# Plain products for the first four jobs of each feed-forward block, deferred normalisation, and chunks of 4, 3 and 4 quads

**Profile.** One profiled execution on the slowest core, in us unless ns is written; L12 is line 12 of the kernel. 1 busy time (PEld: TensorE's weight loads), 2 busy tenths in 40 slices (PEclk: granted clock), 3 DMA queues, 4 the chain that ended last, 5 costly groups with the idle time before them and its releaser, 6 DMA issues.

```text
span 1342.8 us, 25505 instructions
## 1 busy us (share of the span) xinstructions
PE 1270.2 (95%) x10321; PEld 1227.7 (91%) x10321; DVE 945.4 (70%) x1338; ACT 625.9 (47%) x984; POOL 216.7 (16%) x200
## 2 busy tenths in 40 slices
PE   5799999999988999999999999999689999999987
PEld 4799999999988999998898899888689999999987
DVE  4788878887885267576866535533868878887886
ACT  4455545555554143326533623312545545554554
POOL 2122222322210000002111000101032222222220
PEclk7899999999988999998999999999899999999988
DMA  8488888888745223325055673533288888888852
GB/s 199 95 170 174 167 179 170 179 177 171 142 83 127 79 79 80 80 79 142 14 127 166 223 238 126 210 132 89 42 187 166 174 173 176 173 179 177 162 120 73
DMA packets 314998, 191.34 MB, mean 142 GB/s; under 512 B 10966, under 2 KB 303040, under 8 KB 314884
## 3 DMA queue, kind: packets, MB, share of 16 engines
q1 hardware_dynamic: 237296, 127.71, 33.2%
q0 software_dynamic: 77424, 61.88, 27.1%
q10 hardware_dynamic: 164, 0.16, 0.0%
HBM read 181.82 MB, written 7.88 MB: 141 GB/s over the span
## 4 chain that ended last, share of the span: by engine, by line
PE 80%; DVE 11%; issue 3%; ACT 2%; DMA 2%; SPq 1%; POOL 0%; DVEq 0%; ACTq 0%
PE ps L2117 77%; DMA slots<-in_ffn_w_up 2%; DVE ring_w L1274 2%; DVE xf L1294 1%; PE ps L2578 1%; DVE xs_lo L1303 1%; ACT ring_w L811 1%; PE ps L2687 1%; DVE lv_qk L1580 0%; ACT w_hi L752 0%; DVE w_lo L1240 0%; DVE acc L1251 0%; DVE hf L1380 0%; DVE hs_lo L1398 0%; DVE xf L1315 0%
## 5 line engine op out<-in xcount | busy, mean ns | idle before, releaser
L2117 PE MATMUL ps<-xs_hi,ring_w 128*128 128x272 f32 x2464 | 474.7, 292 | 18.0 <-issue 7.9
L2117 PEld LDWEIGHTS ps<-xs_hi,ring_w 128*128 128x128 f32 x2464 | 393.0, 191 | 20.2 <-issue 12.9
L1274 DVE TENSOR_TENSOR ring_w<-slots,ring_w 128x1024 fp32r<-128x1024 f32 (+3 forms) x274 | 288.4, 1054 | 120.4 <-ACT ring_w L811 120.0
L2117 PE MATMUL ps<-xs_lo,ring_w 128*128 128x272 f32 x1232 | 360.3, 292 | 0.0
L811 ACT ACTIVATE ring_w<-slots 128x1024 fp32r<-128x1024 f32 (+3 forms) x274 | 251.3, 924 | 198.0 <-DVE slots L1282 96.7
L2117 PE MATMUL ps<-hs_hi,ring_w 128*128 128x272 f32 x1232 | 239.9, 294 | 16.7 <-DVE hs_lo L1398 8.3
L2117 PEld LDWEIGHTS ps<-xs_lo,ring_w 128*128 128x128 f32 x1232 | 235.3, 191 | 0.0
L2117 PEld LDWEIGHTS ps<-hs_hi,ring_w 128*128 128x128 f32 x1232 | 197.2, 192 | 20.0 <-issue 10.0
L2117 PE MATMUL ps<-hs_lo,ring_w 128*128 128x272 f32 x616 | 180.5, 293 | 0.0
L2117 PE MATMUL ps<-xn_hi,w_hi 128*128 128x272 f32 x736 | 156.8, 293 | 1.9 <-DVE w_lo L1240 1.9
L2117 PE MATMUL ps<-xn_hi,w_lo 128*128 128x272 f32 x736 | 154.7, 290 | 0.0
(11 more groups left out here) (377 smaller groups left out, 1568.0 us busy)
## 6 DMA issues: line engine op xcount, KB each, us to landing
slots<-in_ffn_w_gate SPq DMA_DIRECT2D x110, 256.0 KB, 3.4
slots<-in_ffn_w_up SPq DMA_DIRECT2D x110, 256.0 KB, 3.4
slots<-in_ffn_w_down SPq DMA_DIRECT2D x80, 256.0 KB, 3.3
raw<-in_w_in SPq DMA_DIRECT2D x30, 512.0 KB, 3.8
slots<-in_ffn_w_gate POOLq DMA_DIRECT2D x44, 256.0 KB, 5.7
slots<-in_ffn_w_up POOLq DMA_DIRECT2D x44, 256.0 KB, 5.6
slots<-in_ffn_w_down POOLq DMA_DIRECT2D x32, 256.0 KB, 5.5
slots<-in_ffn_w_down SPq DMA_DIRECT2D x40, 192.0 KB, 2.8
```

Source lines behind the costliest of these rows:

```text
L1274: dve.tensor_tensor(ring_part(g, 1), sources(g), ring_part(g, 0).bitcast(F32), ALU.subtract)\
L2117: return pe.matmul(out, lhsT, rhs, start=start, stop=stop, skip_group_check=onto)
```

**Timings so far.**

| what | value |
|---|---|
| time, median of 3 runs | 1351.17 us (1346.67 to 1351.22) |
| profiled execution, its own time | 1344.57 us |
| its span in the profile | 1342.8 us |
| TensorE matmul busy | 1270.2 us, 95% |
| VectorE busy | 945.4 us, 70% |
| ScalarE busy | 625.9 us, 47% |
| mean granted TensorE clock | 0.971 |

**Task.**

```python
def _layer(x, mem_k, mem_v, C0, n0, m0, S0, w):
    ...
    x = x + 0.5 * _swiglu(_rmsnorm(x, w['ffn1_norm_g']), w['ffn1_w_gate'], w['ffn1_w_up'], w['ffn1_w_down'])
    ...
    x = x + o @ w['xattn_w_o']
    x = x + 0.5 * _swiglu(_rmsnorm(x, w['ffn2_norm_g']), w['ffn2_w_gate'], w['ffn2_w_up'], w['ffn2_w_down'])
    return x, C.astype(C0.dtype), n.astype(n0.dtype), m.astype(m0.dtype), S.astype(S0.dtype)
```

**Modification.** In each block the first four jobs (`N_PLAIN`) are computed plainly: four quadrants of the weights (`W11`, `W21`, `W12`, `W22`), each against both halves of the tokens, 96 matmuls a job. Their input is `xe`, x times the gain without `rinv`; `rinv` is multiplied in when the gate is evicted, and again after the silu, ahead of the product with up. The norm's own matmuls stand behind the first two products of a block, and the matmuls of `spin` that stood ahead of it are gone. The input sums for the seven products are made during the plain jobs, one group of partitions (`j`) at a time. The plain jobs have no loads that add. The chunks hold 4, 3 and 4 quads where they held 4, 4 and 3. `hs_hi` and `hs_lo` become one tile `hs`, and the waits are renumbered.

The core of the diff:

```diff
-        P1, P2, P3, P4, P5, P6, P7 = range(7)
-        ENTRY = (P1, P2, P5, P6, P7, P4, P3)
-        X_ORDER = (1, 3, 4, 6, 5, 7, 2)
+        P1, P2, P3, P4, P5, P6, P7, W11, W12, W21, W22 = range(11)
+        N_PLAIN = 4
...
-        CHUNKS = ((0, 4), (8, 4), (16, 3))
+        CHUNKS = ((0, 4), (8, 3), (14, 4))
...
-            for p_ in ENTRY:
-                SEQ += [(N_JOB * n, p_), (N_JOB * n + 1, p_)]
-            pairs = [(k, k + 1) for k in range(base_, base_ + 14, 2)]
-            for J in range(N_JOB * n + 2, N_JOB * (n + 1)):
+            for J in range(N_JOB * n, N_JOB * n + N_PLAIN):
+                SEQ += [(J, W11), (J, W21), (J, W12), (J, W22)]
+            pairs = [(k, k + 1) for k in range(base_, base_ + 4 * N_PLAIN, 2)]
+            for J in range(N_JOB * n + N_PLAIN, N_JOB * (n + 1)):
...
+                if plain(J):
+                    for q, (m, h), name in ((0, (0, 0), "main"), (3, (1, 0), "main"), (1, (0, 1), "job"), (2, (1, 1), "job")):
+                        if J % N_JOB >= 2:
+                            sp.wait_ge(sem("prod_lo"), below(J - 2, {0: W11, 3: W21, 1: W12, 2: W22}[q]))
+                        sp.dma_start(block(q), src[m][:, h * nk:(h + 1) * nk, :]).then_inc(sem(f"{name}_in{J % 2}"), 16)
+                    return
...
+            split_hi(0)
+            act.wait_ge(sem("x_act"), NC)
+            act.wait_ge(sem("xs_made"), 1)
+            for d in range(5):
+                norm_hi(G_FFN1, d, sem("x_dve"), 0 if d < 4 else NC)
+            split_hi(1)
+            for d in range(5, ND):
+                norm_hi(G_FFN1, d, sem("x_dve"), NC)
+            for c in range(2, NC):
+                x_square(c)
             act.wait_ge(sem("xs_in"), 16)
             x_square(NC)
-            first_hi(0)
             norm_inverse(0, B_N1)
...
-            residual(U_XO, range(B_XO, B_XO + ND), 16, None, lambda k: None)
-            first_hi(1)
+            residual(U_XO, range(B_XO, B_XO + ND), 16, G_FFN2, lambda k: None)
+            split_hi(G_FIRST[1] + 1)
...
+            def plain_out(J, m):
+
+                b_ = x_bank(J) + 2 * m
+                dve.wait_ge(sem("prod_mm"), AT[J, (W12, W22)[m]] + 1)
+                if JOBS[J][0] == "gate":
+                    dve.tensor_tensor(two_of(gt, m), ps[:, b_:b_ + 2, 0:HT], rhalf, ALU.mult).then_inc(sem("tile_read"), 1)
+                else:
+                    dve.tensor_tensor(two_of(hf8, m), ps[:, b_:b_ + 2, 0:HT], two_of(gt, m), ALU.mult)\
+                       .then_inc(sem("h_made" if m else "tile_read"), 1)
+
+            def plain_scale(J):
+
+                dve.wait_ge(sem("silu_done"), SILU_NO[J][1])
+                g4 = gt[:, :, :].rearrange("p (m h) t -> p m h t", m=2)
+                link(dve.tensor_tensor(g4, g4, rhalf[:, 1::-1, :].unsqueeze(1).broadcast_to([128, 2, 2, HT]), ALU.mult))
...
+            def plain_product(i):
+
+                J, p_ = SEQ[i]
+                n, m, kh = JOBS[J][1], int(p_ in (W21, W22)), int(p_ in (W12, W22))
+                pe.wait_ge(sem("prod_lo"), GROUP_OF[i] + 1)
...
+                for j in range(4):
+                    cols_, d = slice(128 * j, 128 * j + 128), 4 * kh + j
+                    for q, (w, xe) in enumerate(((wh, xe_hi), (wl, xe_hi), (wh, xe_lo))):
+                        if J % N_JOB == 0 and q != 1:
+                            pe.wait_ge(XN_MADE[q // 2], 24 * n + d + 1)
+                        for half in range(2):
+                            ins = mm(ps[:, x_bank(J) + 2 * m + half, 0:HT], w[:, cols_], xe[:, d, half * HT:(half + 1) * HT],
+                                     kh == 0 and j == 0 and q == 0, kh == 1 and j == 3 and q == 2)
+                ins.then_inc(sem("prod_mm"), 1)
...
-            norm(0, B_N1)
-            pe.wait_ge(evac, 1)
-            spin(24, 7)
             for i in range(N_PROD):
-                product(i)
-            first_two(U_IN, B_IN, xn_hi, xn_lo, XN_MADE, 0, 1)
+                if i == 2:
+                    norm(0, B_N1)
+                if plain(SEQ[i][0]):
+                    plain_product(i)
+                else:
+                    product(i)
+            first_two(U_IN, B_IN, xn_hi, xn_lo, XN_MADE, 8, 1)
...
-            norm(3, B_N4)
-            pe.wait_ge(evac, B_N4 + 1)
-            spin(24, 7)
-
...
             for i in range(N_PROD, 2 * N_PROD):
+                if i == N_PROD + 2:
+                    norm(3, B_N4)
+                if plain(SEQ[i][0]):
+                    plain_product(i)
+                    continue
```

More of the change, by code:

```diff
@@ L139, in build @@
         own_head, p = at("own_head", [128, H * B], p)
-        p = AT_HS
+        p = AT_XN
         xp_nat, p = at("xp_nat", [128, NC, D], p)
@@ L145, in build @@
         x_junk, p = at("x_junk", [128, D], p)
-        xf, p = at("xf", [128, 8, 4, HT], p)
+        assert p <= AT_HS
+        xe_hi, p = at("xe_hi", [128, ND, T], AT_HS + 2 * 7 * HT * 4, F32R)
+        xe_lo, p = at("xe_lo", [128, ND, T], p, F32R)
+        xf8, p = at("xf8", [128, 8, HT], p)
         assert p <= AT_SLOTS
@@ L366, in build @@
                     SEQ += [(J, P1), (J - 1, P3)]
-                pairs += [(k,)] if J == N_JOB * n + 2 else [(k, k + 1)]
+                pairs += [(k,)] if J == N_JOB * n + N_PLAIN else [(k, k + 1)]
                 k = len(SEQ)
@@ L375, in build, with plain, nth, gate_of_quad @@
         AT = {jp: i for i, jp in enumerate(SEQ)}
-        assert N_JOB % 2 == 0 and N_PROD == 7 * N_JOB
-        RING_AT = (3, 0)
+        assert N_JOB % 2 == 0 and N_PROD == 7 * N_JOB - 3 * N_PLAIN
+        RING_AT = (0, 0)
         CHAIN = [k for k in range(len(SEQ)) if SEQ[k][1] in (P1, P6, P7)]
         CHAIN_NO = {SEQ[k]: q for q, k in enumerate(CHAIN)}
+        def plain(J):
+            return J % N_JOB < N_PLAIN
+        def nth(J):
+            return J // N_JOB * (N_JOB - N_PLAIN) + J % N_JOB - N_PLAIN + 1
+        N_NTH = N_JOB - N_PLAIN
+        TILE_NO, SILU_NO, q = {}, {}, 0
+        for J in range(2 * N_JOB):
+            for m in range(2):
+                if plain(J) and (JOBS[J][0], m) != ("up", 1):
+                    TILE_NO[J, m] = len(TILE_NO) + 1
+            if JOBS[J][0] == "gate":
+                SILU_NO[J] = (q + 1, q + (1 if plain(J) else 2))
+                q = SILU_NO[J][1]
+        def gate_of_quad(J):
+            return max(j for j in range(J + 1) if JOBS[j][0] == "gate" and JOBS[j][1:] == JOBS[J][1:])
         def half_size(J):
@@ L454, in adders_to @@
         def adders_to(J):
-            return sum(j[0] != "gate" for j in JOBS[:J + 1])
+            return sum(JOBS[j][0] != "gate" and not plain(j) for j in range(J + 1))
         def all_adders():
@@ L531, in load_job @@
                 sp.dma_start(block(0), src[0][:, 0:nk, :]).then_inc(sem(f"main_in{J % 2}"), 16)
-                if J % N_JOB >= 2:
+                if not plain(J - 2):
                     sp.wait_ge(sem("prod_lo"), below(J - 2, P3))
@@ L626, in add_on_load @@
                                    accum_op=ALU.add).then_inc(sem(f"sum_in{J % 2}"), 16)
-            for J in range(N_JOB):
+            for J in range(N_PLAIN, N_JOB):
                 add_on_load(J)
@@ L727, in _ @@
             load_cache(a["cache_mem_v"], 7, V_BUF[7])
-            for J in range(N_JOB, 2 * N_JOB):
+            for J in range(N_JOB + N_PLAIN, 2 * N_JOB):
                 add_on_load(J)
@@ L772, in norm_hi @@
                     act.wait_ge(ready, value)
-                act.activation(xn_hi[:, d, :], x[:, d, :], ACT.Copy, scale=gains[:, gain + d:gain + d + 1])\
+                dst = xe_hi if gain in (G_FFN1, G_FFN2) else xn_hi
+                act.activation(dst[:, d, :], x[:, d, :], ACT.Copy, scale=gains[:, gain + d:gain + d + 1])\
                    .then_inc(sem("xnh_done"), 1)
@@ L824, in product_done @@
                     act.wait_ge(sem("prod_mm"), k + 1)
[L825 to L828, removed]
+                    if nth(J) > 2 and p_ != P7:
+                        act.wait_ge(sem("fs_read"), nth(J) - 2)
+                    if nth(J) > 1 and p_ == P7:
+                        act.wait_ge(sem("c22_read"), nth(J) - 1)
                     act.activation(part_of(J, p_), ps[:, x_bank(J), 0:HT], ACT.Copy, scale=-1.0 if p_ == P7 else 1.0)\
@@ L855, in tile_done @@
                 if n == 0:
-                    norm_hi(G_MIX, d, sem("fs_read"), J + 1)
-                    square(d, x[:, d, :], sem("fs_read"), J + 1)
+                    norm_hi(G_MIX, d, sem("fs_read"), nth(J))
+                    square(d, x[:, d, :], sem("fs_read"), nth(J))
                 else:
-                    square(24 + d, x[:, d, :], sem("fs_read"), J + 1)
+                    square(24 + d, x[:, d, :], sem("fs_read"), nth(J))
             def kind_at(k, p_, kind):
                 return 0 <= k < 2 * N_PROD and SEQ[k][1] == p_ and JOBS[SEQ[k][0]][0] == kind
[L865 to L869, removed]
             def ffn(n):
-                first, end = N_PROD * n, N_PROD * (n + 1)
```

(139 more changed lines are left out.)

157 lines of the change are left out of this document (82 added, 75 removed).

**After the run.** The edit saved 3.8% of the run time.

The changed kernel took 1298.58 us (median of 4 runs, 1297.84 to 1300.23) where the kernel before took 1350.85 (1346.67 to 1351.22): a ratio of 0.9621, 95% interval 0.9600 to 0.9643. The forecast of 1318 us, with a range from 1305 to 1333, had the direction, but the gain was 52 us where it said 33.

What follows compares the result with a forecast made beforehand. TensorE was taken to bound the blocks, with waits at their entries. From 45 us gained came off 12 of added matmuls; with perhaps 1 gained in the tail and 1 or 2 taken back, 33 us, so 1318 us, range 1305 to 1333.

Steps and rivals of the forecast that it cites:

- The main cause: At the two feed-forward entries, where TensorE waits: plain products need only x times the gain; 45 us come off.
- The cost of the added matmuls: In the eight plain jobs of both blocks: 96 more matmuls, 12 us at 0.125 us each.
- The entries: Starts of both feed-forward blocks: a gain of 22 us at the first and 23 at the second.
- the reckoning of before: Old entries: first block as if begun at 44 us; second at 963, with 26 us lost after work ending near 937.
- perhaps 1 us: In the tail: the later chunk of four leaves more cover, a gain of perhaps 1 us.
- The 1 or 2 us to be taken back: The switch to seven products and VectorE's new evictions may take back 1 or 2 us of the gain.
- The base: The time of the kernel before, from which the 33 us gain was taken; the prediction itself does not state it.
- The rival: At both entries: weight loads and splits hold them in place, only added matmuls show, 1363 us; chance of slower 0.04.

Runs made afterwards that it cites:

- the first trace of before: The kernel before, unchanged, in its first traced execution: 1344.6 us.
- the third: The kernel before, unchanged, traced once more after two earlier traces: 1356.51 us, one execution.

**Why the prediction was right in direction and short in size.**

**The main cause was named, and is shown.** The gain comes from the two entries of the feed-forward blocks, where TensorE no longer waits for the norm, for normalised inputs, for their seven sums, and for the adding loads of weights. The first product of the first block started at 15.0 us where it had started at 34.2, and the second block followed the work ahead of it after 2.4 us where that had been 18.1. With the chunks put back to 4, 4 and 3 quads, so that only this part of the change was left, the kernel took 1308.35 us: 42.6 of the 52.3 us. Putting the norm back ahead of the first plain product, with a wait for `rinv`, cost 13.7 us; so the norm's place is the smaller part. The rest of what the entries gave, 29 us by subtraction and net of the added matmuls, is put to the plain product itself, whose inputs and weights are ready without sums: before, an adding load of weights landed at 26.3 and at 945.7 us, and VectorE's sums of weights and then its inputs stood behind it. The matmuls of `spin` that also went were not what held the entries: they ended 2.4 us ahead of the first block's first product, and in the second block 0.1 us behind the last input that it needs. The 13.7 us hold the new order of VectorE's work as well, so the split between the two parts is rough.

**The cost of the added matmuls was right.** The forecast charged 96 more matmuls at 0.125 us, 12 us. The pace of steady work after is the same, 319 in 40 us, and all 768 plain matmuls of `xe` are in the trace.

**The entries were sized short, by 6 us in the traces and 11 by the medians** (the other 5 are the base, below). The forecast took each block "as if begun" at the time from which steady work would have given the same count, and said 44 us before and 22 after for the first; for the second, 26 us lost before and 3 after. Counted in the traces (matmuls that read `ring_w`, the block's weights) at 40/319 us a matmul:

| as if begun | matmuls of the block, until | before | after | gain | forecast |
|---|---|---|---|---|---|
| first block | 263 and 474, until 80 us | 47.0 | 20.6 | 26.4 | 22 |
| second block | 350 and 753, until 1010 us | 966.1 | 915.6 | | |
| second block, less the end of the work ahead, at 935.9 before and 910.2 after | | 30.2 | 5.4 | 24.8 | 23 |

The step that failed is the reckoning of before. It added one stretch of low clock and one wait at each entry, and left out a wait of 0.55 us, one of 0.58 and a second stretch of low clock, 4.6 us (4.8 in the second block) for 24 matmuls that take 3.0 at the pace: 3 us at each entry. At the second, the work ahead also ended at 935.9 us and not 937. The new first entry came a little better than forecast, 20.6 against 22, with 0.92 us of wait for the norm and 18 matmuls in the first 3.6 us; the second lost 5.4 us and not 3, of which 1.95 was a wait for the first weights.

**The chunks were the largest miss of any one term: 1 us forecast, 9.8 measured.** With plain products in both, the kernel took 1308.35 us with chunks of 4, 4 and 3 quads and 1298.58 with 4, 3 and 4. The step that failed is "perhaps 1 us" of cover in the tail: it counted the tail, and not the waits at the end of both blocks. In a chunk of three quads every down job has 63 matmuls, about 8 us, and at the end of each block the evictions and the norm's work on each finished tile are done beside them; with the old chunks VectorE was behind at three jobs in the first block and two in the second. TensorE waited 6.9 us for it with 4, 4 and 3 quads and 1.5 with 4, 3 and 4, and behind the waits the mixer's first matmuls ran at the low clock. With 0.7 us less of wait for `hs`, the hidden features, this is 6.1 of the 9.8 us, and the low clock is part of the rest. The profile of before had it: the wait of 6.9 us for evictions stood in its list of waits, but not among the rows from which the forecast was summed. The chunks of 4, 3 and 4 alone, in the kernel before, gave 6.4 us.

**The 1 or 2 us to be taken back were 3.** At the switch from plain jobs to seven products TensorE waits some 0.5 and 1.0 us for a split of weights, in each block, 3.1 us in all; they are within the 20.6 and 915.6 above.

**The base was a short execution.** The gain was summed from a trace of 1344.6 us and taken off a median of 1351.2, as if the two had the same waits. About 5 us of the gain are time that this trace did not have, and no run shows where all of it stands. Traces of the same kernel at 1352.6 and 1356.5 us show a wait of 5.7 and 8.5 us for the third job's adding loads, where the trace in hand showed 3.5; that wait has no counterpart in the trace after, whose four first jobs have no adding loads. But in the trace of 1352.6 us, the one near the median, only 2.1 of the 8.0 us that it is longer stand ahead of the mixer, and 4.3 in the mixer and attention, which the change leaves alone. Holding back the loads that crowd the third job's left a wait of 4.0 us in one trace, while the median fell by 5.5. The runs of the changed kernel spread over 2.4 us (4 runs) where 13 runs of before spread over 8, so the varying time seems to have gone; the cause stays open. The miss of 19 us is thus roughly 9 for the chunks, 6 for the entries and 5 for the base.

**The rival did not happen.** Weight loads and splits were to hold both entries where they were, for 1363 us. At the second entry a split of weights does end the wait, but that wait is 1.95 us.

**What to carry to other kernels.**

Where a fast algorithm needs prepared operands, run the first pieces of work in the plain form, on inputs that are ready, and prepare beside them: here 12 us of extra matmuls bought first products that came 35 us earlier, in the two blocks together. Put the short pieces where little other work stands beside them, and long ones where norms and evictions crowd in. Read the list of waits of the whole kernel, not of the changed place alone, and set the time of the traced execution against the median before summing: a wait on DMA can be longer in the usual run than in the trace.

**What the runs showed of the hardware.**

A wait of TensorE that the profile puts down to "issue" ended, in each of five traces with the same first jobs, 0.1 us after an eviction on VectorE, and that eviction stood behind a sum that waited for loads that add. It varied from 3.5 to 8.5 us between executions of the same kernel, and was 1.2 in a kernel with the same entry. Two adding loads of 256 KB took 6.3 us to land in the first trace of before (median), beside five plain loads, and 8.8 in the third; over the whole first trace the medians of such loads are 5.5 to 5.7 us, and of plain ones 3.3 to 3.4. Short waits can cost more than their length: behind four of them in 24 us (1.45, 1.45, 2.03 and 1.95, with the old chunks) the granted clock was 0.50, the 1.2 GHz level, and a pair of matmuls took 0.66 us where it takes 0.41; behind the first two, which were followed by 63 matmuls in 8.6 us and 54 in 7.0, the granted clock was still 1.00.
